# Attention with a minimum as its mask, divisions a step later, paired score and output matmuls, and a pipelined last combine

**Profiler page.** The page is one execution under the profiler, slowest core; times in us unless marked ns, Lnnn a source line. Parts: engine busy times, 40 slices in busy tenths (PEclk is TensorE's granted clock), DMA queues, the critical chain, the costliest instruction groups (busy, mean ns, idle before and its releaser), DMA issues.

```text
span 2065.7 us, 34679 instructions; the slowest of 8 cores (2026.8 to 2065.7 us)
## 1 busy us (share of the span) xinstructions
PE 1423.7 (69%) x11459; PEld 954.4 (46%) x11459; DVE 818.4 (40%) x2140; ACT 805.1 (39%) x1560; POOL 534.5 (26%) x558
## 2 busy tenths in 40 slices
PE   3888888743677687721488888888882588888443
PEld 2766666622565465510234443443331366666322
DVE  2556666661222122210234454564445132333255
ACT  2444444421333233321266555555542233434243
POOL 3001111134322232141243222421121523232320
PEclk8999999975989899855789787887876799999655
DMA  9999856564789798679999937522687488888465
GB/s 162 271 188 126 122 83 93 83 148 115 170 224 223 181 225 213 177 140 132 136 149 134 155 77 126 125 62 52 112 143 183 159 267 273 268 256 275 157 205 163
DMA packets 96901, 338.30 MB, mean 164 GB/s; under 512 B 34671, under 2 KB 45295, under 8 KB 85512
## 3 DMA queue, kind: packets, MB, share of 16 engines
q0 software_dynamic: 54736, 190.18, 53.4%
q1 hardware_dynamic: 41992, 145.91, 21.6%
HBM read 539.44 MB, written 185.60 MB: 351 GB/s over the span
## 4 chain that ended last, share of the span: by engine, by line
PE 41%; DMA 17%; DVE 14%; issue 9%; ACT 7%; another core or an unknown queue 5%; POOL 3%; POOLq 1%; DVEq 1%; ACTq 0%; SPq 0%
PE psb L906 10%; PE psb L599 6%; DMA sb_arena<-wcat,sb_o_rw 5%; DMA sb_wov<-wcat,sb_o_rw 4%; PE psb L1219 3%; PE psb L330 3%; PE psb L255 3%; PE psb L611 3%; PE psb L1245 2%; DMA sb_arena<-w_in 2%; PE psb L1272 2%; DMA wb<-wcat 2%; DMA sb_y<-ys,sb_slot 2%; PE psb L929 2%
## 5 line engine op out<-in xcount | busy, mean ns | idle before, releaser
L1012 DVE TENSOR_TENSOR sb_hd<-psb,sb_sil 128x320 bf16<-128x320 f32 (+1 forms) x128 | 58.6, 458 | 512.1 <-PE psb L906 325.3
L599 PE MATMUL psb<-sb_xnA,sb_arena 128*128 128x256 bf16 (+1 forms) x1728 | 208.0, 285 | 24.0 <-DMA sb_arena<-w_in 20.7
L599 PEld LDWEIGHTS psb<-sb_xnA,sb_arena 128*128 128x128 bf16 x1728 | 173.3, 106 | 52.9 <-issue 28.8
L906 PE MATMUL psb<-sb_xT,sb_arena 128*128 128x160 bf16 x2048 | 154.3, 234 | 56.7 <-ACT sb_xT L952 45.8
L906 PEld LDWEIGHTS psb<-sb_xT,sb_arena 128*128 128x128 bf16 x2048 | 142.9, 98 | 84.7 <-issue 84.7
L929 PE MATMUL psb<-sb_arena,sb_hd 128*128 128x512 bf16 (+1 forms) x640 | 165.3, 389 | 1.3 <-ACT sb_yh L971 1.3
L130 POOL DMA_INDIRECT xs<-sb_xr,sb_slot x66 | 74.6, 1131 | 349.4 <-DVE sb_slot L440 306.8
L952 ACT ACTIVATE sb_xT<-psb 128x1024 bf16<-128x1024 bf16 x64 | 65.5, 1024 | 199.0 <-PE psb L869 122.0
L126 POOL DMA_INDIRECT sb_xo<-xs,sb_o_rx x64 | 65.9, 1029 | 297.5 <-PE psb L869 288.7
L1415 DVE TENSOR_TENSOR sb_OT<-psb,sb_rden 64x256 bf16<-64x256 f32 x128 | 53.4, 417 | 224.4 <-ACT sb_rden L1333 221.0
L961 ACT ACTIVATE sb_sil<-psb 128x320 f32<-128x320 f32 (+1 forms) x128 | 52.6, 411 | 173.7 <-PE psb L906 173.6
(11 more groups left out here) (209 smaller groups left out, 2848.0 us busy)
## 6 DMA issues: line engine op xcount, KB each, us to landing
wb<-wcat POOLq DMA_DIRECT2D x47, 1536.0 KB, 21.5
sb_arena<-wb SPq DMA_DIRECT2D x47, 1536.0 KB
ys<-sb_ym SPq DMA_DIRECT2D x64, 512.0 KB
sb_arena<-wcat POOLq DMA_DIRECT2D x17, 1536.0 KB
sb_xg<-xs SPq DMA_DIRECT2D x64, 256.0 KB
xs<-sb_zrow POOLq DMA_DIRECT2D x1, 10240.0 KB, 116.2
sb_h<-xT POOLq DMA_DIRECT2D x8, 1024.0 KB, 67.1
ys<-sb_yh SPq DMA_DIRECT2D x64, 128.0 KB, 10.4
```

The lines of the kernel that those rows point to most:

```text
L599: mm = nc.tensor.matmul(ph(bank, half, n), lhsT=wcol(j, c, part), rhs=xn[ti % 2][:, c, :n], start=(c == 0), stop=(c == NCH - 1))
L906: mm = nc.tensor.matmul(ps[:, bank * 512 + f * n:bank * 512 + (f + 1) * n], lhsT=w_[:, col:col + 128], rhs=x_[:, c, 0:n], start=(c == 0), ...
```

**Starting point.**

| what | number |
|---|---|
| device time, median of 3 (lowest, highest) | 2079.13 us (2078.09, 2081.23) |
| profiled execution, its time and its slowest core's span | 2066.86 us, 2065.7 us |
| spans of the 8 cores | 2026.8 to 2065.7 us |
| whole span: PE, DVE, ACT, POOL busy | 1423.7, 818.4, 805.1, 534.5 us |
| 1200 to 1500 us (attention), summed from six stretches of 50 us: PE, DVE, ACT, POOL busy | 257.4, 155.4, 166.9, 80.8 us |
| the same for a tile of 70.66 us | 60.6, 36.6, 39.3, 19.0 us |
| chain that ended last: PE, DMA, DVE, ACT | 41%, 17%, 14%, 7% |

**Computes.**

```python
# layer 0
h = h + short_conv_mixer(rms_norm(h), w_in, conv_w, w_out)
h = h + hierarchical_moe(rms_norm(h), ...)      # 4 groups x 8 experts, top 2 in the best group
# layer 1
k, v = split(rms_norm(h, kv_norm_g) @ w_kv); k = rope(k)
q = rope(rms_norm(h, attn_norm_g) @ w_q)        # 16 heads of 64, 4 key heads
s = einsum(q, k_band) * 64 ** -0.5              # 128 queries see the previous and their own block of 128 keys
s = where(band & (kpos >= 0), s, -1e30)         # 0 <= query - key < 128
p = softmax(concat([s, sink]))[..., :-1]
h = h + (p @ v_band) @ w_o
h = h + hierarchical_moe(rms_norm(h), ...)
return rms_norm(h, final_norm_g)
```

**Change tried.**

- Attention: a step handles one key block for two key heads (two score banks, the two heads' matmuls alternate); the mask becomes a minimum on VectorE after the exponential; the sink enters as key 0 of the previous block, with its own row of the table; values are kept in two copies (Vc, Vp).
- The division runs two steps after the scores and the normalization on VectorE one step after the division.
- The output projection makes two chunks of 128 features a step, in four steps of a tile, with one addition for both.
- xq is made on GpSimd, xk on ScalarE; the sum of squares is taken from one activation over several chunks.
- Router: tokens are the weights of the matmul and the router's 36 columns move, so that the logits come out by token, with no transposes.
- Weight copies of layer 1 begin at step 12, every 2.6 steps, where they began at step 2, every 3.
- Last stage: six pairs of gather buffers, a pipeline by steps, and 3 of 8 output chunks on GpSimd.

```diff
-            elif i == 4:
-                act.wait_ge(S("route"), D_ + 1)
-                act.wait_ge(S("logits"), D_)
-                nc.scalar.activation(out=B["lgT"][:, :n], in_=ps[0:36, 3584:3584 + n], func=AF.Copy).then_inc(S("lgT"), 1)
...
-                    mm = nc.tensor.matmul(ps[0:36, 3584:3584 + n], lhsT=B["wr"][:, c, :], rhs=B["x32"][:, c, :n],
-                                          start=(c == 0), stop=(c == NCH - 1))
+                        mm = nc.tensor.matmul(ps[:, 3584 + 64 * b:3584 + 64 * b + 36], lhsT=B["x32"][:, c, 128 * b:128 * b + 128], rhs=B["wr"][:, c, :],
+                                              start=(c == 0), stop=(c == NCH - 1))
...
-                        if k >= 2 and (k - 2) % 3 == 0 and (k - 2) // 3 < len(COPIED[1]):
-                            copy_w(1, (k - 2) // 3)
+                        for i in range(NE):
+                            if k == 12 + 13 * i // 5:
+                                copy_w(1, i)
...
-                    for kbi, kb in enumerate((cur - 1, cur)):
-                        r = ring(kb)
-                        o = psum[kbi][:, :].rearrange("p (i x) -> p i x", i=4)
-                        for n_, (K_, Q_) in enumerate(((KA, QA), (KB, QB))):
-                            nc.tensor.matmul(o, lhsT=K_[gs, r * 128:r * 128 + 128], rhs=Q_[q][gs, :, 128 * qb:128 * qb + 128], start=(n_ == 0), stop=False)
-                        mm = nc.tensor.matmul(o, lhsT=identb[:], stop=True, start=False,
-                                              rhs=mask[:, kbi * 128:kbi * 128 + 128].unsqueeze(1).to_broadcast([128, 4, 128]))
-                    mm.then_inc(S("score"), 1)
+                    for n_, (K_, Q_) in enumerate(((KA, QA), (KB, QB))):
+                        for m in range(2):
+                            gs = slice(32 * (g0 + m), 32 * (g0 + m) + 32)
+                            mm = nc.tensor.matmul(psum[m][:, :].rearrange("p (i x) -> p i x", i=4), lhsT=K_[gs, r * 128:r * 128 + 128],
+                                                  rhs=Q_[q][gs, :, 128 * qb:128 * qb + 128], start=(n_ == 0), stop=(n_ == 1))
+                    mm.then_inc(S("score"), 1)
...
-                    nc.tensor.matmul(psum[bank][:, :], lhsT=vsink[32 * g:32 * g + 1, :], rhs=esrow[32 * g:32 * g + 1, :],
-                                     start=False, stop=True).then_inc(S("pv"), 1)
...
+                    if kbi == 0:
+                        nc.vector.tensor_tensor(out=pt[:], in0=pt[:], in1=tab[P % 2][:], op=ALU.min).then_inc(S("pt"), 1)
+                    else:
+                        p3 = pt[:].rearrange("p (i x) -> p i x", i=8)
+                        nc.vector.tensor_tensor(out=p3, in0=p3, in1=mask[:, 128:256].unsqueeze(1).to_broadcast([128, 8, 128]),
+                                                op=ALU.min).then_inc(S("pt"), 1)
...
+                OUT = (28, 29, 32, 33)
...
+                        for ti, v in part_at(k, 20, 8):
+                            PV_dve(ti, v)
+                        for ti, s in part_at(k, 17, 8):
+                            SC_dve(ti, s)
...
+                        ti = tile_at(k, 7)
+                        if ti is not None:
+                            pool.wait_ge(S("rsF"), ti + 1)
+                            pool.wait_ge(S("out%d" % (ti % 2)), 16 * (ti // 2))
+                            t0, n = tiles[ti]
+                            nc.gpsimd.tensor_tensor(out=ob[ti % 2][:, NV:NCH, :n], in0=h[:, NV:NCH, t0:t0 + n],
+                                                    in1=rstd[:, :n].unsqueeze(1).to_broadcast([128, NCH - NV, n]), op=ALU.mult).then_inc(S("fxn"), 1)
```

More of the change, by code:

```diff
@@ L185, in sc_count @@
         def sc_count(q, blocks):
-            return 32 * len([b for b in range(blocks) if b % 4 == q])
+            return 32 * len([b for b in range(blocks) if b % 2 == q])
         SEQS = []
@@ L238, in barrier, with SQ_act, SS_pe @@
                 e.wait_ge(S("bar"), 4 * nbar[0])
[L241 to L245, removed]
+        def SQ_act(p, sq, t0, n, lo, hi):
+            nc.scalar.activation(out=sq[:, lo:hi, :n], in_=h[:, lo:hi, t0:t0 + n], func=AF.Square).then_inc(S("sq" + p), 1)
+        def SS_pe(sq, bank, n, lo, hi):
@@ L246, in SQ_act @@
             for c in range(lo, hi):
[L247 to L265, removed]
+                mm = nc.tensor.matmul(ph(bank, 0, n), lhsT=onesb[:], rhs=sq[:, c, :n], start=(c == 0), stop=(c == NCH - 1))
@@ L793, in moe_sp @@
                 def moe_sp():
-                    for q in range(4):
+                    for q in range(2):
                         sp.wait_ge(S("sc%d" % q), sc_count(q, NKB + 16 * l))
@@ new lines, in PV_pe @@
+                def PV_pe(ti, v):
+                    V_ = unit(ti, v)
+                    p = v // 2
+                    qb, g = p // 2, 2 * (p % 2) + v % 2
+                    cur = (tiles[ti][0] - 2) // 128 + qb
+                    bank = 2 + v % 2
+                    pe.wait_ge(S("pt"), 2 * (V_ // 2) + 2)
+                    pe.wait_ge(S("vcopy"), v_done(cur))
+                    pe.wait_ge(S("attn"), 2 * V_ - 2)
+                    for kbi, lhs in enumerate((Vp[:, (cur - 1) % 6, g, :], Vc[:, cur % 4, g, :])):
+                        mm = nc.tensor.matmul(psum[bank][:, :], lhsT=lhs, rhs=PT[(2 * (V_ // 2) + kbi) % 3][:, (v % 2) * 512:(v % 2) * 512 + 512],
+                                              start=(kbi == 0), stop=(kbi == 1))
+                    mm.then_inc(S("pv"), 1)
@@ new lines, in stream_pe @@
+                        for ti in tiles_at(k, 11):
+                            VPROJ_pe(ti)
+                        for ti, i in part_at(k, 12, 4):
+                            pe.wait_ge(S("wq"), 32)
+                            pe.wait_ge(S("xq"), 8 * ti)
+                            wait_bank4(use4[("q", ti, i)])
+                            PROJ_pe(ti, wq3, xq, 256 * i)
+                        for o in range(4):
+                            for ti in tiles_at(k, OUT[o], 1):
+                                OPROJ_pe(ti, o)
@@ L1420, in stream_dve @@
                 def stream_dve():
+                    dve.wait_ge(S("tab"), 16)
+                    for i in range(2):
+                        nc.vector.tensor_copy(out=tab[i][:].rearrange("p (i x) -> p i x", i=8),
+                                              in_=mask[:, 0:128].unsqueeze(1).to_broadcast([128, 8, 128])).then_inc(S("tabs"), 1)
                     for k in range(STEPS):
-                        for ti in range(1, NT):
-                            if 0 <= k - 8 * ti - 16 < 8:
-                                PV_dve(ti, k - 8 * ti - 16)
@@ L1438, in stream_dve @@
+                        for ti, s in part_at(k, 17, 8):
+                            SC_dve(ti, s)
+                        for ti in tiles_at(k, 10):
+                            rope_dve(ti, k_rope(ti))
+                        for ti, i in part_at(k, 12, 4):
+                            rope_dve(ti, q_rope(ti, i))
+                        for o in range(4):
+                            for ti in tiles_at(k, OUT[o], 1):
+                                oadd_dve(ti, o)
                         for hf in (1, 0):
@@ L1475, in phase_final @@
+                NV = 5
+                y1 = [sb(st, "y1_%d" % i, [128, D], F32) for i in range(AHEAD)]
+                y2 = [sb(st, "y2_%d" % i, [128, D], F32) for i in range(AHEAD)]
                 ob = [sb(st, "ob%d" % i, [128, NCH, TW], F32) for i in range(2)]
-                N = norm_scratch(st, "F", 4)
+                sq = sb(st, "sqF", [128, NCH, TW], BF16)
+                rstd = sb(st, "rstdF", [128, TW], F32)
                 tiles = TILES[1]
+                NT = len(tiles)
                 NB = OWN // 128
+                STEPS = NB + 6
@@ L1489, in final_act @@
-                def final_act():
-                    for b in range(NB):
-                        act.wait_ge(S("fa%d" % (b % 3)), 16 * (b // 3 + 1))
-                        act.wait_ge(S("fturn"), 2 * (b - 2) + 2)
-                        nc.scalar.activation(out=z[b % 2][:], in_=y1[b % 3][:], func=AF.Copy, scale=slotw[1][:, b, 0:1]).then_inc(S("fscale"), 1)
-                        if b % 2 and b >= 3:
-                            final_norm_act((b - 3) // 2)
-                    final_norm_act(7)
@@ new lines, in final_act @@
+                def final_act():
+                    for k in range(STEPS):
+                        if k < NB:
+                            act.wait_ge(S("fy%d" % (k % AHEAD)), 32 * (k // AHEAD + 1))
+                            nc.scalar.activation(out=y1[k % AHEAD][:], in_=y1[k % AHEAD][:], func=AF.Copy, scale=slotw[1][:, k, 0:1]).then_inc(S("fscale"), 1)
+                        ti = tile_at(k, 5)
+                        if ti is not None:
+                            t0, n = tiles[ti]
+                            act.wait_ge(S("fadd"), 4 * ti + 4)
+                            act.wait_ge(S("ssF"), ti)
+                            SQ_act("F", sq, t0, n, 0, NCH)
```

(12 more changed lines are left out.)

611 lines of the change are left out of this document (312 added, 299 removed).

**After the run.** Change in run time: -3.7%.

| | before | after |
|---|---|---|
| device time, median of 4 (lowest, highest) | 2080.18 us (2078.09, 2120.85) | 2000.77 us (1992.41, 2013.71) |
| ratio, 95% interval | | 0.9625 (0.9539 to 0.9711) |
| whole span: PE, DVE, ACT, POOL busy | 1423.7, 818.4, 805.1, 534.5 us | 1319.9, 869.5, 751.2, 638.7 us |

The kernel is faster by about 79 us. One run of each kernel (2120.85 us before, 2003.25 us after) was disturbed and is not in the ratio.

The account below looks back on a forecast made before the run. The prediction took a loop of waits through all engines to bound attention, not TensorE alone. From 2079 us it took 92 for eight tiles, 15 for the stage's start and 15 for the last combine: 1957 us, range 1885 to 2030.

Parts of the forecast that it names:

- A loop through all engines: Attention: TensorE looks like the limit, but the chain of waits loops through all engines; one tile of 256 tokens takes 70.66 us.
- the wait for the division leaves the loop: Attention: VectorE's output normalization waited 164.6 us, 162.1 of it for ScalarE's division; with the division a step later this goes.
- Eight tiles, each 11.5 us shorter, 92 us: Attention: each tile falls from 70.66 to about 59 us, counted for all eight tiles.
- The next limit is VectorE, and a tile takes 59 us: Attention: with the added minimum, VectorE stands near 46 us a tile and limits next, with router steps that wait on each other.
- The minimum of 128x1024: Attention, VectorE: added eight times a tile, at most 1.2 us each, some 9 us a tile.
- Later copies give 15 us at the stage's start: Start of the attention stage, bound by transfers: weight copies starting at step 12 instead of 2 save about 15 us.
- Last combine 15 us faster: Last stage: more gathers ahead and three chunks of eight on GpSimd give some 15 us of its 120.
- Router and first stage at nothing: Router matmul with tokens still: twice the instructions with short rows, counted as nothing; the sum has no first-stage term.

**Why the prediction was right and wrong.**

The forecast was 1957 us (range 1885 to 2030), 122 us less; measured were 2000.77 us, 79 us less (ratio 0.9625, 0.9539 to 0.9711).

**The main cause of the outcome.** The attention stage needs far less of its engines, and then its first half stands against the transfers. Without the copies of layer 1's weights, which share GpSimd's queue with the stage's gathers and scatters, the stage takes 669.7 us before and 535.2 us after; with them 701.2 and 614.7 us. So the change removed 134.5 us, and 86.5 us could be seen. The queue is busy 98.7% of attention where it was 66.7%. In the first four of its eight tiles of 256 tokens the copies cost 48 us, in the last four 3 us. The last combine gave 28.2 us more; the convolution with its routing gave 21.8 us back. Which part of the change removed how much of the 134.5 us is open for the larger share: the two parts that were tried on the kernel before give 57 us of attention together.

**A loop through all engines held the tile of 70.66 us, not TensorE's throughput or transfers: right, but incomplete.** Without copies the kernel before kept 485.9 of 493.9 us between first and last exponential, so transfers had next to no part; and without the mask and sink matmuls TensorE was busy 10 us less in such a tile, which got only 3 us shorter. But "the wait for the division leaves the loop" was only a piece: with the later division alone the kernel took 2068.77 us (0.9973, 0.9940 to 1.0007) and that stretch 479.8 us, since VectorE then waited 180 us for TensorE. Without mask and sink matmuls alone the stretch took 462.7 us, with both parts 437.0 us, against 406.9 us of the changed kernel. The rest comes from parts that I counted at nothing, among them the scores in pairs of different rows (90.29 to 45.33 us of busy TensorE); their share of the time was not isolated.

**Eight tiles, each 11.5 us shorter, 92 us: the sum is near by luck.** First to last exponential gained 87.0 us. But only tiles 3 to 6 had the 70 to 72 us from which I counted. The first two took 50 us and gained nothing, and the last two, of 59.9 and 47.5 us, gained 15.1 and some 18 us. Tiles 3 to 6 got 14 us shorter on the average, not 11.5.

**The next limit is VectorE, and a tile takes 59 us: the step that failed for the first half.** There the limit is the transfer queue: tiles 1 to 4 take 38.3 to 52.4 us without copies and 50.9 to 65.3 us with them. I had read the DMA share as a matter of the stage's start only. The trace of the kernel before had the sum: over 490 us of attention 21 copies with the gathers took 66.7% of the queue, and 28 of them now take 98.7%. A tile that gets shorter meets the same bytes in less time, and the later start moved more copies into attention. For the second half the step is near: tiles 5 and 6 take 55.0 and 52.8 us with copies and 54.3 and 51.4 us without, and VectorE is the busiest engine, 43.99 us of 54.70, where I had 46 us; that it is the limit was not isolated. The minimum of 128x1024 was taken at 1.2 us and measures 0.69 to 0.75 us. The bound at 1.2 us came from a float32 row of 512 elements with one operand in PSUM; in bfloat16 1024 elements take as long as those. The page "VectorE: DVE Perf Modes" of the Trainium skill, in its perf-mode tier table, has twice the rate for this operation on bfloat16 in SBUF; the 692 ns of 1024 elements in bfloat16 beside 681 ns of 512 in float32 agree.

**Later copies give 15 us at the stage's start: wrong as a gain.** The stretch up to the first exponential did shrink, by 37.3 us, but with the copies at the steps of the kernel before the whole stage takes 613.5 us where it took 614.7 us, so they gave nothing. It moved transfers into a part that was about to fill.

**Last combine 15 us faster: right, mis-sized.** It gave 28.2 us (120.1 to 91.9). The help of GpSimd is hardly the reason: VectorE's own output chunks took 26.1 us of busy time when it made all 64 and take 25.1 us for 40. TensorE's wait for VectorE's mix of two rows fell from 76.0 to 36.6 us, which points to the earlier gathers and the new order of steps; no run parted them.

**Router and first stage at nothing: wrong.** The experts of layer 0 start 21.8 us later. Two row buffers in place of four made the next block wait for scatters behind the 10 MB zero fill, 44.96 us of the chain; with four buffers 15 to 17 us came back. The prediction did not see that line of the diff at all. The router's matmuls in this stage went from 5.26 us (granted clock 0.67) to 6.68 us (0.54) a tile; I had seen twice the instructions and counted no cost.

In numbers: forecast -107 us for the streamed stage, -15 for the last and 0 for the others; measured -86.5 and -28.2 us, +28.0 us up to the streamed stage and +4.0 us for the experts of layer 1. The largest error is the first stage, the next the transfer bound.

**What to carry to other kernels.**

When a change makes a stage shorter, first add up what its transfer queue must move in it: divide the busy time of the queue by the new length. If that comes near 1, expect to lose part of the gain, but don't take the queue for the limit yet: a full queue cost 48 us in four tiles here and 3 us in the next four. Taking the copies out, in the kernel before and in the changed one, shows in two runs how much of a gain a shared queue hides, and the length of each tile shows where. Read the length of every tile before you multiply one of them: four of eight had the 70.66 us. A wait of 221 us in the profile is no gain of 221 us: take it out alone, see who is next (here TensorE, 180 us), and read each buffer count of a diff as a change of who waits for whom.

**What the runs showed of the hardware.**

**Score matmuls of 32 rows overlap when they go to two banks from different rows, in either order.** In the kernel before, all four score matmuls of a unit used the same 32 rows of the array, and two took 1.03 us at the lower clock and 0.60 us at the higher; in the changed kernel a step uses two groups of 32 rows, and four take 1.03 and 0.61 us. The line was busy for 90.29 us, and is for 45.33 us with the two heads alternating, 45.12 us with one head after the other. The page "TensorEngine Tiling (Array Packing)" of the Trainium skill says under Key Properties that different tiles can run matmuls in parallel; the trace agrees. The starts show how the order comes to have no effect. Here the program issues both matmuls (QA, QB) of one head and then both of the other (start, length, engine, what):

```profile
1201.30 0.39 PE L1266 MATMUL psb<-sb_QA,sb_KA 32*128 32x512 bf16 x2
1201.53 0.38 PE L1266 MATMUL psb<-sb_QB,sb_KB 32*128 32x512 bf16 x2
```

The QA matmul of the second head has started with that of the first, 0.2 us ahead of the QB matmul that stands before it in the program; that the compiled program keeps this order is not shown. The profile models the ends of matmuls, which leaves some doubt about the busy times, and no run here turned them into device time.

**A float32 matmul with few moving columns is paid by its weights.** 128 tokens as weights and 36 columns moving took 3.88 us for 32 instructions at a granted clock of 0.95 (121 ns each), where 36 weights and 256 columns took 3.58 us for 16 at 1.00 (224 ns each): a seventh of the columns, half the time an instruction, twice the instructions. Loading the weights was busy for 3.79 of 3.80 us in the one, 1.82 of 3.70 us in the other.

**VectorE can stand for microseconds beside GpSimd.** A comparison of 128x8, 168 ns in the median, took 4.7 us in three tiles of attention and some 2 us in a fourth; in the kernel before it never did. The timeline of the changed kernel without copies, core 7 (start, length, engine, what):

```profile
1125.20 4.71 DVE L379 TENSOR_TENSOR sb_r_gm<-sb_r_gm,sb_r_tm 128x8 f32<-128x8 f32 x1
1125.55 4.33 POOL L1146 TENSOR_TENSOR sb_arena<-sb_h,sb_rstdK 128x1024 f32<-128x1024 f32 x2
```

It ends as GpSimd's two products of 128x1024 end. The page "SBUF — State Buffer" of the Trainium skill, section "Who interferes with whom", says that a VectorE instruction with two SBUF inputs contends with a GpSimd instruction that reads SBUF; the trace agrees. In the last stage, where GpSimd now makes 3 of 8 output chunks at 1116 ns each, VectorE's own chunks went from 478 to 688 ns and its mix of two rows from 1276 to 1546 ns, so that VectorE gained nothing by the help.
